# The 84 cache row copies of an inference layer, issued in the linear attention or in the dilated attention

### Which function is being tuned?

```python
SWA_PATTERNS = ((128, 1), (512, 4), (2048, 16))

def _dilated_step(q, k_new, v_new, buf, window, dil):
    Lb = buf.shape[1]
    L, E = q.shape[1], q.shape[-1]
    kv_all = jnp.concatenate([buf, jnp.stack([k_new, v_new], axis=2)], axis=1)
    ...
    return o, lse, kv_all[:, L:]
```

### Which lines change?

The list of copies is made before the linear attention. SyncE issues it there in 14 batches of six; batch i waits until the k projection of tile i - 1 (counted from 0) is done. The fence at the end of the linear attention has SyncE, and only SyncE, wait for the copies. The copies in the dilated attention are gone. Nothing else is different.

```diff
--- before.py
+++ after.py
@@ -1100,6 +1100,14 @@
             retire(0)
 
 
+        copy_chunks = []
+        for g, (win, dil) in enumerate(SWA):
+            for bb in range(4):
+                for r0 in range(0, win - 1, 128):
+                    r1 = min(r0 + 128, win - 1)
+                    copy_chunks.append((swa_s[g][bb, r0:r1, :], cch[g][bb, r0 + 1:r1 + 1, :]))
+        cc_st = sig("cache_rows_copied", "hw_dma")
+
         with ExitStack() as st:
             la = sb(st, "la", [128, 512], BF16)
             tE = sb(st, "tE", [128, 512], F32)
@@ -1182,9 +1190,17 @@
                 for n in range(4):
                     window_load(n, CHUNK_COLS[n])
 
+            def copy_rows(i):
+                n = len(copy_chunks)
+                sy.wait_ge(k_mm.sem, k_mm.b + i)
+                for dst, src in copy_chunks[(i - 1) * n // 14:i * n // 14]:
+                    cc_st.land(sy.dma_start(out=dst, in_=src))
+
             def gla_sync():
                 for q in range(4):
                     sl = slice(q * 512, (q + 1) * 512)
+                    for i in range((1, 6, 10, 14)[q], (6, 10, 14, 15)[q]):
+                        copy_rows(i)
                     sy.wait_ge(aa_ok.sem, aa_ok.b + 32 * (q + 1))
                     if q == 2:
                         sy.wait_ge(a_st.sem, a_st.b + 32)
@@ -1413,19 +1429,12 @@
             gla_tensor()
             gla_scalar()
             gla_vector()
-            fence(sync_only=(a_st, gp_st))
+            fence(sync_only=(a_st, gp_st, cc_st))
             retire(0)
 
         stW.close()
 
 
-        copy_chunks = []
-        for g, (win, dil) in enumerate(SWA):
-            for bb in range(4):
-                for r0 in range(0, win - 1, 128):
-                    r1 = min(r0 + 128, win - 1)
-                    copy_chunks.append((swa_s[g][bb, r0:r1, :], cch[g][bb, r0 + 1:r1 + 1, :]))
-        cc_st = sig("cache_rows_copied", "hw_dma")
 
 
 
@@ -1597,9 +1606,6 @@
                 for x in groups:
                     if x.kind == "q" and x.tb == 2 and x.m0 >= 2 and x.m0 < 11:
                         halo_load(x.m0 + 1)
-                    if x.gi >= 8 and copy_chunks:
-                        dst, src = copy_chunks.pop(0)
-                        cc_st.land(sy.dma_start(out=dst, in_=src))
                     if x.kind == "k" and x.n:
                         j, g = units[x.m0]
                         W = min(SWA[g][0], T)
```

### What did one profiled run look like?

The page is one execution under the profiler, slowest core; times in us unless marked ns, Lnnn a source line. Parts: engine busy times, 40 slices in busy tenths (PEclk is TensorE's granted clock), DMA queues, the critical chain, the costliest instruction groups (busy, mean ns, idle before and its releaser), DMA issues.

```text
span 3342.5 us, 50924 instructions; the slowest of 8 cores (3305.5 to 3342.5 us)
## 1 busy us (share of the span) xinstructions
PE 3112.5 (93%) x18292; PEld 1555.8 (47%) x18609; DVE 1373.2 (41%) x2108; ACT 920.8 (28%) x1509; POOL 85.5 (3%) x137
## 2 busy tenths in 40 slices
PE   2999999689999999896999997999999999999998
PEld 1555555245444455443545553544444444444443
DVE  1457775244310254473756734522222222222333
ACT  3567774012311344211222234211111111111111
POOL 0000000000000000000010000000000000000000
PEclk9999999799999999898999998999999999999999
DMA  8455445865441100499899716731222213136553
GB/s 205 121 176 145 125 121 104 219 158 165 133 110 36 26 14 33 70 173 170 144 158 168 131 32 159 186 78 38 50 46 41 55 34 61 35 61 110 204 196 119
DMA packets 167779, 368.35 MB, mean 110 GB/s; under 512 B 80243, under 2 KB 115748, under 8 KB 148132
## 3 DMA queue, kind: packets, MB, share of 16 engines
q1 hardware_dynamic: 115576, 240.28, 25.9%
q0 software_dynamic: 49648, 108.00, 20.6%
q10 hardware_dynamic: 2312, 16.81, 1.2%
HBM read 398.84 MB, written 121.63 MB: 156 GB/s over the span
## 4 chain that ended last, share of the span: by engine, by line
PE 88%; DMA 4%; issue 2%; DVE 2%; ACT 2%; SPq 1%; another core or an unknown queue 1%; DVEq 0%; ACTq 0%
PE bank L2474 20%; PE bank L1675 11%; PE bank L2598 7%; PE bank L2480 7%; PE bank L1198 7%; PE bank L545 5%; PE bank L985 5%; PE bank L425 5%; PE bank L991 4%; PE bank L2110 2%; PE bank L979 2%; PE bank L977 2%; PE bank L1640 1%; PE bank L523 1%; PE bank L415 1%
## 5 line engine op out<-in xcount | busy, mean ns | idle before, releaser
L1675 PE MATMUL bank<-hTo,ringB 128*128 128x512 bf16 x1886 | 439.2, 385 | 37.9 <-DMA ringB<-w 22.4
L2508 DVE TENSOR_TENSOR mg<-bank,sg 128x512 f32<-128x512 f32 (+1 forms) x240 | 140.6, 586 | 661.9 <-PE bank L2480 639.4
L2474 PE MATMUL bank<-hTo,ringB 128*128 128x512 bf16 x1498 | 345.6, 380 | 9.0 <-issue 6.8
L2474 PE MATMUL bank<-hTo,ringA 128*128 128x512 bf16 x1496 | 343.8, 379 | 2.4 <-issue 0.2
L2493 ACT ACTIVATE sg<-bank 128x512 f32<-128x512 f32 (+1 forms) x240 | 122.9, 512 | 782.6 <-PE bank L2474 782.2
L1675 PEld LDWEIGHTS bank<-hTo,ringB 128*128 128x128 bf16 x1920 | 190.1, 100 | 260.7 <-issue 50.3
L2474 PEld LDWEIGHTS bank<-hTo,ringB 128*128 128x128 bf16 x1536 | 150.0, 98 | 187.9 <-issue 9.5
L2474 PEld LDWEIGHTS bank<-hTo,ringA 128*128 128x128 bf16 x1536 | 149.6, 98 | 179.4
L425 PE MATMUL bank<-khr,hr 128*128 128x512 bf16 x724 | 173.4, 379 | 9.4 <-DVE G L674 3.6
L545 PE MATMUL bank<-ringA,hTr 128*128 128x512 bf16 x765 | 178.2, 387 | 0.4 <-issue 0.3
L1815 DVE TENSOR_TENSOR t2s<-bank,actA 64x512 f32<-64x512 f32 x192 | 132.2, 688 | 5.9
(11 more groups left out here) (411 smaller groups left out, 4297.8 us busy)
## 6 DMA issues: line engine op xcount, KB each, us to landing
xr<-xs SPq DMA_DIRECT2D x48, 1024.0 KB, 7.0
s_s<-c SPq DMA_DIRECT2D x72, 512.0 KB, 18.0
actA<-xs SPq DMA_DIRECT2D x32, 1024.0 KB, 6.4
Zs<-stg SPq DMA_DIRECT2D x69, 256.0 KB, 3.7
ringB<-w POOLq DMA_DIRECT2D x32, 512.0 KB, 13.8
y_own<-actA ACTq DMA_DIRECT2D x16, 1024.0 KB, 4.1
ringB<-wgm POOLq DMA_DIRECT2D x8, 1536.0 KB, 11.0
ringA<-wgm POOLq DMA_DIRECT2D x8, 1536.0 KB, 11.0
```

Source lines behind the costliest of these rows:

```text
L1675: m_ = te.matmul(b_main[x.gi % 3][:, :], lhsT=wch[:, n % 4, c, :], rhs=hTo[:, x.tb, c, :], start=c == 0, stop=c == NCH - 1)
L2474: m_ = te.matmul(bank[n % 4][:, 0:N], lhsT=wgt[k][:, br, c, :], rhs=rhs, start=c == 0, stop=c == NCH - 1)
L2508: d = br_ok.up(ve.tensor_tensor(out=dst[:, 0:N], in0=bank[4 + n % 4][:, 0:N], in1=sg[n % 3][:, 0:N], op=ALU.mult))
```

### How fast was the old version?

| | before |
|---|---|
| time, median of 3 runs (lowest, highest) | 3327.04 us (3326.45, 3327.11) |
| span of the profiled execution, slowest core | 3342.5 us |
| spans of the 8 cores | 3305.5 to 3342.5 us |
| TensorE busy over the span | 93% |
| DMA engines, linear attention, 1150 to 1250 us | share 0.03, 12 GB/s |
| DMA engines, dilated attention, 1440 to 1460 us | share 0.96, 133 GB/s |
| DMA engines, dilated attention, 1750 to 1850 us | share 0.98, 170 GB/s |
| copies `s_s<-c` 512 KB, from issue to landing, median | 18.0 us |
| wait of TensorE for a weight load (`ringB<-w`) in the dilated attention, by core | 7.1 to 23.3 us |
| wait of TensorE for ScalarE's key rows (`kst`) there, by core | 3.6 to 14.9 us |
| first and last issue of a copy | 1457.4 and 1832.5 us |

### What was predicted before the run?

The prediction took TensorE to bound the kernel before and after the change. It summed 22 us of waits and 3 us of slow matmuls gone, less 5 us added, to 20 us less: 3307 us, range 3294 to 3320 us.

### Did it help?

Run time stayed within half a per cent, down by 0.24%.

The kernel after took 3321.28 us (median of 12 runs) beside 3328.70 us for the kernel before in the same runs. The ratio is 0.9976, with a 95% interval from 0.9965 to 0.9986: about 8 us faster, where 20 us were forecast, and 1.3 us above the upper end of the range.

A forecast was written before the change was run, and what follows sets the result against it.

The forecast's parts named there:

- The gain in the dilated attention: Dilated attention: taking 44.0 MB of copies out of its saturated DMA stretch was to gain 25 us.
- 22 us of waits: Dilated attention: TensorE's waits, behind them one weight load that came late (22.4 us), were to go, about 22 us.
- 3 us of slow matmuls: Dilated attention: matmuls at a low clock after the waits were to go, 3 us.
- the late weight load: Dilated attention: one late weight load, waited for 22.4 us, 7 to 23 us on other cores; expected gone.
- ScalarE's stored key rows: Dilated attention: cores with less of the weight wait show up to 15 us on stored key rows that land late.
- The wait for the first rotary product: Wait of 7.0 us, predicted to stay, since it comes from tables loaded after the fence.
- The cost at the first tile: Linear attention, first tile: six copies beside the last weight block's second half make it some 5 us late, once.
- The end of the copies: Linear attention: six copies per tile, 180 GB/s; with stores and tables some 275 us, ending near 1383, before the 1398 us fence.
- The strongest way to a slower kernel: Copies at 133 GB/s end near 1474 us, holding later rotary tables back some 70 us: about 3372 us; chance of slower 0.05.

### Why was the prediction right and where it was wrong?

**The main cause of the outcome.** The change is 8 us faster (ratio 0.9976, 0.9965 to 0.9986) and not 20, because the first six copies now run beside the load of the last weight block of the linear attention. That load took 13.1 to 13.7 us before and 24.6 to 29.0 us after on four of the eight cores, TensorE waited 10.3 to 14.7 us for it there, and the 16 matmuls behind the longest wait took 5.70 us instead of 3.62 us (granted clock 0.57 in the ten us around their start). From the first matmul of the stage's first tile to the same matmul of its last, these cores took 272.7 to 276.7 us instead of 259.7 us, and they were the four that ended last. With six of the 84 copies moved there and all others left in the dilated attention, the kernel was 8 us slower than before (1.0024, 1.0012 to 1.0036). With 60 copies in the linear attention, five to a tile from the second tile on and none in the last ones, and the other 24 in the middle of the dilated attention, it was 26 us faster than before (0.9923, 0.9906 to 0.9940): the collisions with that load and with the transfers at the stage's end were gone, and all the copies still made.

**The gain in the dilated attention: right in place, and in size for the mean of the cores.** The prediction had 22 us of waits and 3 us of slow matmuls go. From the first to the last projection matmul the stage took 599.2 us before and 575.8 us after in the mean of the cores, 23.4 us less, or 15.5 to 35.8 us by core. The wait for the late weight load (7.1 to 23.3 us by core, 15.9 us in the mean) was gone, and that for ScalarE's stored key rows fell from 9.2 to 3.6 us in the mean. The prediction took the 22 us of one core and left the key rows out of its sum, so that 25 us came so near the mean of 23.4 us is in part luck; its 3 us for the clock were not measured apart. The wait for the first rotary product, which was to stay, stayed (up to 7.5 us before, up to 8.0 us after). With 78 copies left out altogether the stage took 573.0 us. The gain was in the stage's beginning: with nothing changed but the copies put 28 groups later in the same stage, it took 574.9 us and the whole kernel 0.9931 (0.9917 to 0.9944) of before.

**The cost at the first tile: the step that failed, by its size.** The prediction saw that the weight block has only just landed when it is used, and that copies beside its second half would make it late, "some 5 us". The tiles lost 13.0 to 17.0 us on four cores and 0.9 to 3.2 us on the other four. Two things were missing from the 5 us.

First, it took the core alone, as if only its own six copies shared with its own load. With the first batch held until the core's own load had landed, seven cores had the load in 12.9 to 17.0 us, but on one it took 23.7 us and was waited for 9.4 us, with none of the core's own copies out. Without copies beside it the load never took more than 15.7 us, so copies of another core are what is left to explain it. And the four cores that lost only 0.9 to 3.2 us had their own six copies beside their load all the same. How much each side adds was not measured apart. The Trainium skill says in HBM Reference, under Specifications (TRN2), that the two cores of an HBM domain share its bandwidth. The runs fit that: of the cores 0 and 1, 2 and 3, 4 and 5, 6 and 7, exactly one each had the late load in the kernel after, and again with the six copies alone.

Second, the low clock after the wait stood in the sum at nothing: of the 13.0 to 17.0 us, 2.1 to 2.7 us are more than the wait itself. With 25 us gained and 13 to 17 us lost the prediction's own sum would have come to 8 to 12 us, where 8 us were measured.

**Which cores pay: not seen.** In the kernel after the mean loss over the eight cores was 8.5 us in the tiles (268.2 less 259.7), but the metric is the slowest core. In each pair of cores the one with the late load was the one that came to the linear attention later by its own count (1096.6 and 1081.7 us, 1097.7 and 1087.8 us, 1093.8 and 1091.0 us, and narrowly 1092.8 and 1092.0 us). With the six copies alone it was so again, by 8.0 to 13.3 us. The partner's copies may then already have begun. That its earlier start is the reason was not tested, and the cores' counts have no common zero; it is a reading of the pattern. Its consequence is plain in the spans: 3311.5 to 3319.8 us with the late load, 3286.4 to 3298.8 us without.

**The end of the copies: near enough, but with no room.** The prediction had six copies in each tile fill the DMA engines (180 GB/s) and end before the stage does. They moved 171 GB/s at a share of 1.00, and the tiles beside them lost nothing (TensorE busy 199.19 of 200 us). What it did not draw from this is that such a schedule has no room for a later start. With every batch one tile later the weight block came in time on all cores (tiles 259.7 us), but the stretch from the last tile to the first projection grew from 35.9 us before to 45.8 us, through late weight loads and a stop of 5.4 to 10.8 us in the sample's projection. The waits for the first rotary product were 6.8 to 9.4 us, where the kernel after has 0 to 8.0 us, and the kernel stood at 0.9977 (0.9967 to 0.9986). What was won at the start was lost at the other end.

**The strongest way to a slower kernel: did not come.** It needed copies at 133 GB/s, which would still be running long after the stage; they ran at about 171 GB/s.

**The range.** Its upper end, 3320 us, was 13 us above the forecast, and the measured time was 3321.28 us. A cost of 5 us put on a transfer of 13.4 us, in a place with no slack, deserved a range that holds the case in which the transfer takes twice as long, as it did.

### What carries over to other kernels?

A bulk copy is cheap beside a busy engine and dear beside a transfer that lands just in time: look in the new place for the tightest load, and take its time with the engines full, on the slowest core and with the neighbouring cores doing the same. Leave room in the schedule, with fewer transfers than fill the DMA engines and none near the end; in a full one a later start only moved the loss from one end to the other. Before moving work to another stage, try moving it inside its own: a start 28 groups later brought 23 us, the move between stages 8 us.

### What did the runs show of the hardware that was not expected?

- The busy share of the DMA engines does not say how much they move. Over the same 200 us on core 0, five copies in a tile moved 163 GB/s at a share of 0.56, and six moved 171 GB/s at 1.00. The median 512 KB copy took 8.0 us from issue to landing in the one and 25.4 us in the other. Full engines here mean longer transfers more than more bytes.
- With the DMA engines full at the end of the linear attention, TensorE stood still in the middle of a row of short matmuls whose weights had been in use for 16 tiles. With every batch one tile later it did so for 5.4 to 10.8 us on all eight cores, with the first batch held back for up to 8.1 us, in the kernel after for 7.3 us on core 1. The profile names nothing that it waited for. On core 1 of the kernel with every batch one tile later:

```profile
1362.73 0.43 PE L1224 MATMUL bank<-hsT,ringA 128*128 128x4 bf16 x11
1373.97 1.57 PE L1224 MATMUL bank<-hsT,ringA 128*128 128x4 bf16 x53 [10.80 <-issue]
```

  The same DMA engines also carry a queue of the kind "instruction", in packets of 16 KB. Here is its line for this core from 1370 to 1374 us (packets, MB, share of the engines' time); the one packet starts at 1370.76 us and takes 1.99 us:

```profile
q8 instruction: 1, 0.02, 3.1%
```

  On each of the eight cores such a packet ended 0.9 to 1.5 us before TensorE went on, where these packets are otherwise some 10 to 20 us apart. So the stops look like instructions that came late through full DMA engines. The trace does not say for which engine a packet is, and no run was made on it.
